# S5 input projection with its features on partitions, turned into chunk layout by DMA

## The chip, the cores and the metric

The kernel runs on one core of one Trainium2 chip. The metric is the device time of one execution in microseconds (us). Three executions of the kernel before took 1419.96, 1421.19 and 1413.05 us, a median of 1419.96 us.

## The reference, cut to what matters

Two layers process 512 prompt tokens and 64 sample tokens, 576 in all, of width 1024. Each layer is a token mixer, a normalization, a mixture of experts and another normalization. The change lies in the mixer of the second layer, a group-wise complex state-space layer (S5) with 64 groups of 16 channels and 64 complex states a group:

```
u = x @ w_in                                   # 576 x 1024 by 1024 x 1024
bu = einsum('gpc,blgc->blgp', B_bar, u)        # per group, in chunks
states = linear_scan(A_bar, bu, s)             # complex recurrence over the tokens
y = einsum('gcp,blgp->blgc', C, states).real + d * u
z = gelu(y) @ w_out                            # 1024 x 2048
out = val * sigmoid(gate)                      # val, gate = halves of z
```

The kernel treats eight tokens as one chunk. A chunk of one group is a vector of 8 x 16 = 128 numbers (token in chunk, channel), and there are 72 chunks (64 of the prompt, 8 of the sample).

## The kernel before, in words

Everything is written out by hand: each engine has its own list of instructions, and the lists wait for each other through semaphores. The weights are read as fp32 and split by ScalarE (`whi`) and VectorE (`wlo`) into a high and a low part, and each large product is three matmuls (`mm3`, lines 2556 to 2558).

The stage of the change stands between the experts of the first layer and the output projection of the second. Its steps, in the order in which they feed each other:

- `combine_dve` and `combine_act` add the two experts' rows to each of five token tiles (four of 120 tokens, one of 96) and normalize them, about 6.8 us of VectorE a tile. `x_transpose` (TensorE) turns a tile to features on partitions, and `x_hi` (ScalarE) and `x_lo` (VectorE) split it into `ft_hi` and `ft_lo`.
- `token_major` multiplies a tile by `w_in` with tokens on partitions, 2 x 24 matmuls of 512 columns. `u_out` (ScalarE) copies the result to `ub`, SyncE (`s5_sp`) stores it to the DRAM tensor `u_d` (`u_store`) and loads it back as `u72` with a chunk on each partition (`u_load`).
- When all of `u72` has landed, three copies on ScalarE and one on GpSimd regroup it into `u_g` (`by_group`), 64 transposes on TensorE and 16 copies on ScalarE turn it into `ut`: 128 partitions (token in chunk, channel), 64 groups, 72 chunks.
- Beside this VectorE builds two sets of tables. The W tables (`w_products`, 24 instructions in eight turns) are transposed by TensorE (`w_transposes`) into `wl`. The output tables (`o_turns`, nine turns of three instructions) become `ox` and need `ct` and `ctn`, which come from `craw`, sixteen small loads (`c_rows`).
- `x_products` multiplies `ut` by `wl`, in four quarters of the groups; ScalarE (`x_in`) drains each quarter into `zst`, VectorE joins the quarters (`join`, lines 1746 to 1750), steps the recurrence (lines 1768 to 1775) and fills the states between (`between`). ScalarE pads the states (`pad_states`) and TensorE computes `outputs`, transposes them, and the output projection follows with the chunks 2 to 5 of the weights (`load`, `s5_hi`, `s5_lo`).

SyncE issues all of the loads and stores of the stage from one list, in order; a wait there holds up all that is behind it. In `s5_sp` that order is: store 0, three tables, three spilled tiles of `xtok`, eight `c_rows`, store 1, load 0, eight `c_rows`, the other stores and loads, and so on.

Of the kernel before, what the change touches and what calls it, by code (L numbers as in the profile page):

```python
# [13 lines left out]
P = 128  # L14
# [45 lines left out]
def stream_kernel(nc, a, o):  # L60

    with ExitStack() as ctx:
# [483 lines left out]
        mixed = ((s("y"), NT), (s("y"), 4 * NT))  # L546
# [433 lines left out]
        def combine_dve(dve, link, l, behind=None):  # L980
# [15 lines left out]
            for i in range(NT):  # L996
                if l == 1 and i >= SUMMED:
                    dve.wait_ge(s("y"), 4 * NT + i - SUMMED + 1)
# [5 lines left out]
                if behind and i:  # L1004
                    behind(i - 1)
            if behind:
                behind(NT - 1)
# [37 lines left out]
        Z_AT, UT_AT = ar0, ar0 + SLOTS_Z * 2 * PAIRS * 4  # L1045
        SPAD_AT = UT_AT + G * NCH * 4
        UB_AT = RAW_AT[1]
# [5 lines left out]
        spad = [at(f"s5_spad{i}", [P, 2, QP, 2, NCH], SPAD_AT + 4 * 2 * QP * 2 * NCH * i) for i in range(2)]  # L1053
        QT = PAIRS // 4
        SPILLED = 3
        wt = [at(f"s5_wt{i}", [P, QT, CL, GC], w_at)
              for i, w_at in enumerate([Z_AT + 4 * QT * P * k for k in range(4)] + [YT_AT + 8 * CHUNK]
                                       + [XTOK_AT + 4 * D * k for k in range(SPILLED)])]
        wl = at("s5_w", [P, 2, PAIRS, P], W_AT)
        u_g = at("s5_ug", [P, G, CL, GC], W_AT)  # L1060
        mm_ = at("s5_m", [P, G, P], W_AT)
        craw = at("s5_craw", [P, 2, 4, P], UB_AT + 8192)
        u72 = at("s5_u", [P, CL, D], YT_AT)
        ct = at("s5_ct", [P, 2, PAIRS, GC], CH_AT)
        ctn = at("s5_ctn", [P, 2, PAIRS, GC], CH_AT + 4096)
# [1675 lines left out]
```

## Time and profile before

| | |
|---|---|
| runs | 1413.05 to 1421.19 us, median 1419.96 us |
| profiled execution, own time | 1421.67 us |
| its span | 1420.1 us |
| TensorE busy | 1253.0 us, 88% |
| VectorE busy | 995.9 us, 70% |
| ScalarE busy | 715.7 us, 50% |
| GpSimd busy | 128.3 us, 9% |
| mean granted clock of TensorE | 0.928 of full speed |

The span is the time of the profiled execution from the first to the last thing in the trace; the execution's own time is 1.57 us longer. A busy share is an average over the whole span; the stage of the change lies from about 701 to 917 us and looks quite different from the rest.

### The profile page before, as it was taken

Reading aid. Unit: us, or ns where it says so; the run is one execution under the profiler, and the core shown is the slowest. Engines: PE = TensorE matmul, PEld = TensorE weight load, DVE = VectorE, ACT = ScalarE, POOL = GpSimd, SP = SyncE. Lnnn points to the kernel's source line nnn. Section 1 sums busy time; section 2 is a strip of 40 time slices with the busy share of each in tenths; the row PEclk is TensorE's granted clock in tenths of the full one; section 3 lists DMA queues with packets and bytes.
Section 4 is the critical chain, followed back from the end, with each engine's and each line's share of the span. In section 5 each row is a group of like instructions: output and inputs, shape, how many; then the busy total and the mean of one; then the engine's idle time right before and its main releaser. Section 6 shows DMA issues by size and latency. Waiting matters only on the chain.

```text
span 1420.1 us, 17320 instructions
## 1 busy us (share of the span) xinstructions
PE 1253.0 (88%) x6833; PEld 968.1 (68%) x6833; DVE 995.9 (70%) x1060; ACT 715.7 (50%) x644; POOL 128.3 (9%) x191
## 2 busy tenths in 40 slices
PE   6999999698889999999389476899978999999975
PEld 5898889577457677767267376777854777777752
DVE  5885654766757887789587895433365688888857
ACT  4653322311357777777320565622353777777750
POOL 2000000000310000000400110000004000000012
PEclk9999998599899999999789697999989999999997
DMA  9633010162689999998726235441047899999937
GB/s 265 225 84 91 15 64 6 27 211 91 237 290 379 382 389 389 377 387 321 225 59 160 46 66 46 151 178 60 1 178 262 304 410 387 401 386 389 381 117 199
DMA packets 80860, 306.57 MB, mean 216 GB/s; under 512 B 23534, under 2 KB 41578, under 8 KB 68314
## 3 DMA queue, kind: packets, MB, share of 16 engines
q1 hardware_dynamic: 65058, 251.61, 49.9%
q0 software_dynamic: 15744, 54.18, 12.1%
q8 instruction: 38, 0.62, 0.2%
q14 instruction: 20, 0.16, 0.0%
HBM read 267.00 MB, written 36.41 MB: 214 GB/s over the span
## 4 chain that ended last, share of the span: by engine, by line
PE 70%; DVE 17%; DMA 4%; ACT 4%; issue 3%; SPq 2%; POOL 1%; DVEq 0%; ACTq 0%; POOLq 0%
PE ps L2556 19%; PE ps L2557 18%; PE ps L2558 18%; PE ps L821 2%; PE ps L1952 2%; PE ps L846 2%; DVE wlo L753 1%; ACT whi L656 1%; DMA raw<-in_w_in_ab 1%; PE ps L2669 1%; PE ps L1950 1%; DVE hf L2448 1%; PE ps L2667 1%; PE ps L865 1%; DMA ygat<-yg,slot 1%
## 5 line engine op out<-in xcount | busy, mean ns | idle before, releaser
L753 DVE TENSOR_TENSOR wlo<-raw,whi 128x4096 fp32r<-128x4096 f32 x92 | 405.1, 4422 | 121.9 <-ACT whi L656 121.3
L656 ACT ACTIVATE whi<-raw 128x4096 fp32r<-128x4096 f32 x92 | 332.9, 3626 | 57.8 <-DMA raw<-in_moe_w_gate 24.2
L2556 PE MATMUL ps<-whi,xet_lo 128*96 128x512 f32 x528 | 212.5, 402 | 11.3 <-issue 11.1
L2558 PE MATMUL ps<-whi,xet_hi 128*96 128x512 f32 x528 | 208.7, 395 | 0.0
L2557 PE MATMUL ps<-wlo,xet_hi 128*96 128x512 f32 x528 | 208.6, 395 | 0.0
L2556 PE MATMUL ps<-ft_hi,wlo 128*128 128x288 f32 x384 | 120.7, 314 | 3.4 <-DVE wlo L2298 3.4
L2556 PEld LDWEIGHTS ps<-whi,xet_lo 128*96 128x96 f32 x528 | 87.0, 165 | 51.4 <-issue 17.7
L2558 PE MATMUL ps<-ft_hi,whi 128*128 128x288 f32 x384 | 118.0, 307 | 0.0
L2557 PE MATMUL ps<-ft_lo,whi 128*128 128x288 f32 x384 | 117.9, 307 | 0.0
L2558 PEld LDWEIGHTS ps<-whi,xet_hi 128*96 128x96 f32 x528 | 85.7, 162 | 37.0
L2557 PEld LDWEIGHTS ps<-wlo,xet_hi 128*96 128x96 f32 x528 | 85.9, 163 | 34.6 <-issue 1.1
L2556 PE MATMUL ps<-whi,yt_lo 128*120 128x512 f32 (+1 forms) x240 | 97.3, 406 | 13.6 <-DVE yt_lo L2493 7.8
L2556 PE MATMUL ps<-whi,ht_lo 128*96 128x512 f32 x240 | 96.4, 402 | 0.0
L2557 PE MATMUL ps<-wlo,yt_hi 128*120 128x512 f32 (+1 forms) x240 | 96.1, 400 | 0.0
L2558 PE MATMUL ps<-whi,yt_hi 128*120 128x512 f32 (+1 forms) x240 | 95.9, 399 | 0.0
L2558 PE MATMUL ps<-whi,ht_hi 128*96 128x512 f32 x240 | 94.8, 395 | 0.0
L2557 PE MATMUL ps<-wlo,ht_hi 128*96 128x512 f32 x240 | 94.6, 394 | 0.0
L2556 PEld LDWEIGHTS ps<-ft_hi,wlo 128*128 128x128 f32 x384 | 77.1, 201 | 5.1 <-issue 4.0
L2557 PEld LDWEIGHTS ps<-ft_lo,whi 128*128 128x128 f32 x384 | 77.0, 200 | 0.3
L2558 PEld LDWEIGHTS ps<-ft_hi,whi 128*128 128x128 f32 x384 | 76.7, 200 | 0.0
L2556 PEld LDWEIGHTS ps<-whi,yt_lo 128*120 128x120 f32 (+1 forms) x240 | 43.7, 182 | 27.0 <-DVE yt_lo L2493 8.6
L1810 DVE TENSOR_TENSOR sg<-sg,ps 120x512 f32<-120x512 f32 (+1 forms) x10 | 6.9, 686 | 70.9 <-ACT sg L1512 70.9
(467 smaller groups left out, 2134.6 us busy)
## 6 DMA issues: line engine op xcount, KB each, us to landing
raw<-in_moe_w_gate SPq DMA_DIRECT2D x32, 2048.0 KB, 9.6
raw<-in_moe_w_up SPq DMA_DIRECT2D x32, 2048.0 KB, 9.7
raw<-in_moe_w_down SPq DMA_DIRECT2D x32, 2048.0 KB, 11.8
yg<-ysb POOLq DMA_DIRECT2D x32, 384.0 KB, 8.8
xe<-xg POOLq DMA_DIRECT2D x28, 384.0 KB, 8.3
raw<-in_w_in_ab SPq DMA_DIRECT2D x16, 512.0 KB, 6.5
raw<-in_w_out_s SPq DMA_DIRECT2D x4, 2048.0 KB, 8.6
xg<-zeros POOLq DMA_DIRECT2D x4, 1536.0 KB, 13.5
```

What stands on the lines that cost most here:

```text
L656: sa.activation(whi[q][:], raw[home][:], ACT.Copy).then_inc(s(f"hi{q}" + L), 1)
L753: v.tensor_tensor(wlo[q][:], raw[home][:], whi[q][:].bitcast(F32), ALU.subtract).then_inc(s(f"lo{q}" + L), 1)
L821: ins = te.matmul(ps[0:CAP, 2 + half, :], onehot[e][0:n, i, :], xtok[0:n, i, 512 * half:512 * half + 512], start=(i == 0), stop=(i == NT - 1))
L846: ins = te.transpose(ps[:, 4 + k // 4, P * (k % 4):P * (k % 4) + CAP], xe[0:CAP, k:D:KT], ident[0:CAP, 0:CAP])
L865: ins = te.transpose(ps[:, 6, P * k:P * k + CAP], hx[0:CAP, k:F_EXP:4], ident[0:CAP, 0:CAP])
L1950: te.matmul(out, ut[:, g_, :], mm_[:, g_, :], start=True, stop=False)
L1952: ins = te.matmul(out, spad[(i // 2) % 2][:, ri, pair % QP, b, :], ox[:, ri, 1:CL + 1, pair, :], start=False, stop=(ri == 1))
L2448: link(v.reciprocal(f_[:], hp[:]))
L2556: te.matmul(out, l_lo, r_hi, start=first, stop=False)
L2557: te.matmul(out, l_hi, r_lo, start=False, stop=False)
L2558: return te.matmul(out, l_hi, r_hi, start=False, stop=last)
L2667: te.matmul(out, srn[:, q - 1, :] if q < NQ_P else s_in[:], ha_q[:, QUAD * q:QUAD * q + QUAD], start=True, stop=False)
```

## The change

The projection is computed with 128 features on partitions and 288 tokens in a matmul (`u_product`, 16 products of 24 matmuls: eight feature tiles for the first half of the tokens, then eight for the second). It starts when the first three token tiles are split, and their splits stand behind the third normalization in VectorE's list. `u_out` copies each product to `ub`, now one buffer for all features, with the token in the chunk ahead of the chunk. SyncE stores a feature tile (8 groups) whole, and then loads it back with eight DMAs, one for each token in the chunk, straight into 16 partitions of `ut`. A DMA moves 16 x 8 pieces of 72 numbers, 288 bytes each; there are 64 of them. `u72`, `u_g`, the regrouping copies, the 64 transposes and the 16 copies out of PSUM are gone.

The output tables have eight turns in place of nine: the powers are 1 to 8 in place of 0 to 7 and an extra turn, and the power 0 is a copy of `ct` by ScalarE. The memory of the stage is laid out anew: `ut`, `zst`, `spad`, the W tables, `ct`, `ctn` and `craw` change places, four tiles of `xtok` are spilled to DRAM in place of three, the tables are all loaded ahead of the spill, and `c_rows` waits until the spill has landed. Chunk 2 of the output weights is loaded to another buffer; chunk 3 waits until all eight outputs are computed (six before), and chunk 4 no longer waits for the split of chunk 2.

```diff
+        UT_AT = SB0
+        Z_AT = SPL_AT[0]
         QP = 8
-        W_AT = SPAD_AT + 2 * 2 * QP * 2 * NCH * 4
-        CH_AT = W_AT + PAIRS * 2 * P * 4
+        SPAD_N = 4 * 2 * QP * 2 * NCH
+        HOLE_AT = UT_AT + G * NCH * 4
+        SPAD_AT = [Z_AT + SLOTS_Z * 2 * PAIRS * 4, HOLE_AT]
...
+        craw = at("s5_craw", [P, 2, 4, P], x_home[3])
+        ub = at("s5_u", [P, KT, CL, NCH], ub_at)
...
+        pf = at("s5_pf", [P, 2, CL, PAIRS], PF_AT)
...
-        split_slot = [1, 0, 0, 1, 2, 0]
+        split_slot = [1, 0, 1, 2, 0, 1]
...
+        raw_z = at("raw_z", [P, CHUNK], Z_AT)
+        raw_of = [raw[1], raw[0], raw_z, raw[1], raw[0], raw[1]]
...
-                    sp_.wait_ge(s("lo_done"), s5_split(c - 2, 1))
+                    sp_.wait_ge(s("lo_done"), s5_split(3 if c == 5 else 1, 1))
...
+            def u_store(m):
+                sp_.wait_ge(s("ub"), KT + m + 1)
+                sp_.dma_start(u_d[m], ub[:, m]).then_inc(s(f"u_out{m % 2}"), 16)
+
+            def u_load(m):
+                sp_.wait_ge(s(f"u_out{m % 2}"), 16 * (m // 2) + 16)
+                rows = u_d[m].rearrange("(g c) s n -> s c g n", c=GC)
+                for st in range(CL):
+                    sp_.dma_start(ut[GC * st:GC * st + GC, 8 * m:8 * m + 8, :], rows[st]).then_inc(s("ut"), 16)
+
+            sp_.wait_ge(s("ub"), 1)
             table(bb_pr[:], "bb", "pr")
             table(pole24[:].rearrange("p l k r a -> p (l k r a)"), "pole24", "pole24")
             table(s0dk[:], "s0", "dk")
+            table(pf[:].rearrange("p r s a -> p (r s a)"), "pf", "pf")
+            sp_.wait_ge(s("ln_x"), 2 * NT)
+            table(pole1[:].rearrange("p k r a -> p (k r a)"), "pole1", "pole1")
             sp_.wait_ge(s("s5_par"), PAR_A)
-            sp_.wait_ge(s("ln_x"), 2 * NT)
             for i in range(SPILLED):
                 sp_.dma_start(x_d[P * i:P * i + TILES[i][1]], xtok[0:TILES[i][1], i, :]).then_inc(s("s5_par"), 16)
+            sp_.wait_ge(s("s5_par"), PAR_OUT)
+            sp_.wait_ge(s("x_split"), 2 * NT)
             c_rows(0, "re")
-            u_store(1)
-            u_load(0)
             c_rows(1, "im")
-            for i in range(2, NT):
-                if i == NT - 1:
...
+            u_store(0)
+            for m in range(1, KT):
+                u_store(m)
+                u_load(m - 1)
+            u_load(KT - 1)
+
+            sp_.wait_ge(s("s5_fill"), 16)
+            sp_.wait_ge(s("o_c"), 2 * O_TURNS)
+            sp_.wait_ge(s("s5a"), 8)
...
-            sp_.wait_ge(s("y_mm"), 6)
+            sp_.wait_ge(s("y_mm"), 8)
             load(3)
+            sp_.wait_ge(s("w_landed0"), count[0] + 32)
...
-            return ox[:, r_, 0:CL, pairs], (c_of(ct), p_of(0)), (c_of(ctn), p_of(1))
...
+            return ox[:, r_, 1:CL + 1, pairs], (c_of(ct), p_of(0)), (c_of(ctn), p_of(1))
...
         Z_STEPS = NC_P >> LEVELS
-        O_ORDER = (0, 2, 4, 6, 1, 3, 5, 7, 8)
-        O_TURNS = 9
+        O_ORDER = (0, 2, 4, 6, 1, 3, 5, 7)
...
+                half, m = i // KT, i % KT
...
-                              ACT.Copy).then_inc(s("ub"), 1)
+                act.wait_ge(s("comb"), 4 if m == KT - 1 else 3)
+                n2 = HALF // CL
+                sa.activation(ub[:, m, :, n2 * half:n2 * half + n2],
+                              ps[:, i % 4, 0:HALF].rearrange("p (n s) -> p s n", s=CL), ACT.Copy).then_inc(s("ub"), 1)
...
             def behind_norm(i):
-                if i == NT - 1:
-                    u_out(0)
+                for j in {3: (0, 1, 2), 4: (3, 4)}.get(i, ()):
+                    u_out(j)
                 x_hi(i)
 
             combine_act(act, 0, behind_norm)
-            u_out(1)
-
-            for i in range(2, NT):
+            for i in range(5, N_U - 1):
                 u_out(i)
 
+            act.wait_ge(s("s5_par"), PAR_OUT)
             act.wait_ge(s("s5_pt"), 2)
             for part, at_, sign in ((0, ct[:, 0], 1.0), (1, ct[:, 1], -1.0), (1, ctn[:, 0], -1.0), (0, ctn[:, 1], -1.0)):
                 ins = sa.activation(at_.rearrange("p a b -> p (a b)"), ps[:, 5 + part, :], ACT.Copy, scale=sign)
...
-            act.wait_ge(s("u72"), 16 * NT)
-            for i in range(3):
-                dst, src = by_group(i)
-                sa.activation(dst, src, ACT.Copy).then_inc(s("ug_act"), 1)
-
+            u_out(N_U - 1)
+            act.wait_ge(s("y"), Y_U)
             act.wait_ge(s("s5_par"), PAR_A)
             sa.activation(dk[:], s0dk[:, 2 * PAIRS:3 * PAIRS], ACT.Copy)
             sa.activation(zst[:, S_AT].rearrange("p a b -> p (a b)"), s0_in, ACT.Copy).then_inc(s("s5a"), 1)
-            for i in range(G // 4):
-                act.wait_ge(s("s5_fill"), i + 1)
-                sa.activation(ut[:, 4 * i:4 * i + 4, :].rearrange("p g n -> p (g n)"), ps[:, 1 + i % 4, 0:4 * NCH],
-                              ACT.Copy).then_inc(s("s5_drain"), 1)
+            act.wait_ge(s("s5a"), 6)
+            sa.activation(ox[:, :, 0], ct[:], ACT.Copy).then_inc(s("s5a"), 1)
...
-            combine_dve(dve, link, 0, x_lo)
+
+            def behind_norms(i):
+                for j in {2: (0, 1, 2), NT - 1: (3, 4)}.get(i, ()):
+                    x_lo(j)
+            combine_dve(dve, link, 0, behind_norms)
...
                 if p == 0:
                     dve.wait_ge(s("s5a"), 6)
-                    dve.wait_ge(s("s5_par"), PAR_B)
+                    dve.wait_ge(s("y"), Y_U)
                     dve.wait_ge(s("w_m"), W_ALL)
...
+            def u_product(i):
+
+                half, m = i // KT, i % KT
+                tk, cols = slice(HALF * half, HALF * half + HALF), slice(P * (m % 4), P * (m % 4) + P)
+                slot_ = split_slot[m // 4]
+                whc = whi_s5[slot_][:].rearrange("p (k n) -> p k n", n=512)
+                wlc = wlo_s5[slot_][:].rearrange("p (k n) -> p k n", n=512)
+                if i >= 4:
+                    pe.wait_ge(s("ub"), i - 3)
+                pe.wait_ge(s("x_split"), NT + (3 if half == 0 else NT))
+                for k in range(KT):
+                    if half == 0 and m % 4 == 0 and k in (0, KT // 2):
+                        pe.wait_ge(s("lo_done"), s5_split(m // 4, k // (KT // 2)))
+                    ins = mm3(ps[:, i % 4, 0:HALF], whc[:, k, cols], wlc[:, k, cols],
+                              ft_hi[:, k, tk], ft_lo[:, k, tk], k == 0, k == KT - 1)
+                ins.then_inc(s("y"), 1)
...
-            x_transpose(0)
-            for i in range(NT):
-                if i == NT - 1:
-
+            for i in range(3):
+                x_transpose(i)
+            for i in range(N_U):
+                u_product(i)
+                if i in (2, 4):
+                    x_transpose(3 + (i == 4))
+                if i == N_U - 4:
...
-                if i >= 2:
-                    pe.wait_ge(s("ub"), i - 1)
-                pe.wait_ge(s("x_split"), NT + i + 1)
-                token_major(i, i, (1, 0), 0, 2 * i + 1 if i < 2 else None)
-                if i < 2:
-                    x_transpose(2 * i + 2)
-            pe.wait_ge(s("ub"), NT)
-            pe.wait_ge(s("s5a"), 7)
-            for i in range(G // 4):
-                if i % 4 == 0:
-                    pe.wait_ge(s("ug_act" if i < 12 else "ug_pool"), i // 4 + 1 if i < 12 else 1)
-                if i >= 4:
-                    pe.wait_ge(s("s5_drain"), i - 3)
-                for j in range(4):
-                    g_ = 4 * i + j
-                    ins = te.transpose(ps[:, 1 + i % 4, NCH * j:NCH * j + NCH], u_g[0:NCH, g_].rearrange("n t c -> n (t c)"),
-                                       ident[0:NCH, 0:NCH])
-                ins.then_inc(s("s5_fill"), 1)
...
             def x_products(quarter):
-                pe.wait_ge(s("s5_drain"), 16 + 4 * quarter + 4)
+                pe.wait_ge(s("s5_drain"), 4 * quarter + 4)
+                if quarter == 0:
+                    pe.wait_ge(s("ut"), 16 * CL * KT)
```

The list of SyncE around the stores and loads of `u` (`u_d` is the DRAM tensor, `s_ut` the tile `ut`, `s_u` is `u72` before and `ub` in the change) was, before:

```order
L1229 DMA x_d<-xtok 120x1024 x2
L1206 DMA s_craw<-in_s_c_re 128x1x64 x8
L1214 DMA u_d<-ub_255 120x1024 [waits ub]
L1219 DMA s_u<-u_d 15x8192 [waits u_out0]
L1206 DMA s_craw<-in_s_c_im 128x1x64 x8
L1214 DMA u_d<-ub_254 120x1024 [waits ub]
L1219 DMA s_u<-u_d 15x8192 [waits u_out1]
```

The same place of SyncE's list in the change:

```order
L1235 DMA x_d<-xtok 120x1024 x3
L1211 DMA s_craw<-in_s_c_re 128x1x64 [waits x_split,s5_par]
L1211 DMA s_craw<-in_s_c_re 128x1x64 x7
L1211 DMA s_craw<-in_s_c_im 128x1x64 x8
L1218 DMA u_d<-s_u 128x576 [waits ub] x2
L1224 DMA s_ut<-u_d 16x8x72 [waits u_out0]
L1224 DMA s_ut<-u_d 16x8x72 x7
L1218 DMA u_d<-s_u 128x576 [waits ub]
L1224 DMA s_ut<-u_d 16x8x72 [waits u_out1]
L1224 DMA s_ut<-u_d 16x8x72 x7
```

All sixteen `c_rows` now stand ahead of the first store, and eight loads follow each store.

TensorE ahead of the first state products (`s_wt` the W tables, `s_w` is `wl`, `s_ug` is `u_g`) had before, the last group of transposes of `u_g` and the first of W:

```order
L1883 MATMUL ps<-ident,s_ug 128x72 [waits s5_drain]
L1883 MATMUL ps<-ident,s_ug 128x72 x3
L1893 MATMUL ps<-ident,s_wt_183 128x128 [waits s5_drain,w_m]
L1893 MATMUL ps<-ident,s_wt_183 128x128 x3
L1893 MATMUL ps<-ident,s_wt_183 128x128 [waits s5_drain]
```

and in the change, the last transposes of the second quarter of W and the first state products:

```order
L1880 MATMUL ps<-ident,s_wt_186 128x128 [waits s5_drain,w_m]
L1880 MATMUL ps<-ident,s_wt_186 128x128 x3
L1880 MATMUL ps<-ident,s_wt_186 128x128 [waits s5_drain]
L1880 MATMUL ps<-ident,s_wt_186 128x128 x3
L1896 MATMUL ps<-s_ut,s_w 64x72 [waits ut,s5_drain]
L1896 MATMUL ps<-s_ut,s_w 64x72 x15
```

The transposes of W no longer stand behind those of `u_g`, and the wait for the loads of `ut` stands at the first state product.

## Rows read from the trace of the kernel before

**Rows 1.** Windows of the stage: us, busy time of each engine, granted clock, DMA

```profile
core 0: us, PE busy (x) PEld busy (x) DVE busy (x) ACT busy (x) POOL busy (x), PEclk, DMA share, GB/s
784.00:800.00 16.00, 0.00 (x0) 0.00 (x0) 14.46 (x12) 5.15 (x6) 2.59 (x1) 0.55 0.54 97
```

**Rows 2.** Timeline of DVE: start us, us, line, operation, idle time before

```profile
701.10 1.28 DVE L989 SCALAR_TENSOR_TENSOR xtok<-ygat,gate,xtok 120x1024 f32<-120x1024 f32 x1 [5.82 <-DMA ygat<-yg,slot]
707.90 1.28 DVE L989 SCALAR_TENSOR_TENSOR xtok<-ygat,gate,xtok 120x1024 f32<-120x1024 f32 x1
725.68 0.16 DVE L308 RECIPROCAL lnmv<-lnmv 120x1 f32<-120x1 f32 x1 [4.36 <-ACT lnmv L290]
742.91 2.27 DVE L1664 TENSOR_TENSOR ft_lo<-ps,ft_hi 128x480 fp32r<-128x480 f32 x4
785.44 1.23 DVE L1715 TENSOR_TENSOR s_o<-s_ct,s_pf 128x1024 f32<-128x1024 f32 x1 [8.47 <-ACT s_ctn L1405]
819.96 1.49 DVE L1746 TENSOR_TENSOR s_jtmp<-s_z,s_pole 128x608 f32<-128x608 f32 x2
```

**Rows 3.** Timeline of ACT, same columns

```profile
796.25 5.51 ACT L1411 ACTIVATE s_ug<-s_u 72x2048 f32<-72x2048 f32 x3 [10.85 <-DMA s_u<-u_d]
802.88 7.61 ACT L1418 ACTIVATE s_ut<-ps 128x288 f32<-128x288 f32 x16 [0.85 <-PE ps L1883]
916.27 7.31 ACT L1347 ACTIVATE whi<-raw 128x2048 fp32r<-128x2048 f32 x4
```

**Rows 4.** Timeline of PE, same columns

```profile
76.39 0.30 PE L2558 MATMUL ps<-ft_hi,whi 128*128 128x288 f32 x1
76.53 0.29 PE L2556 MATMUL ps<-ft_hi,wlo 128*128 128x288 f32 x1
810.15 3.34 PE L1893 MATMUL ps<-ident,s_wt 128*128 128x128 f32 x16
813.84 1.06 PE L1893 MATMUL ps<-ident,s_wt 128*128 128x128 f32 x8 [0.34 <-ACT s_w L1427]
816.24 1.22 PE L1907 MATMUL ps<-s_ut,s_w 128*64 128x72 f32 x32
```

**Rows 5.** Timeline of SP's DMA issues: start us, us taken by the issue, count

```profile
273.35 0.42 SPq L1182 DMA_DIRECT2D q_dt<-in_s_log_dt  x1
749.50 2.32 SPq L1229 DMA_DIRECT2D x_d<-xtok  x3
751.86 6.48 SPq L1206 DMA_DIRECT2D s_craw<-in_s_c_re  x8
759.36 6.04 SPq L1206 DMA_DIRECT2D s_craw<-in_s_c_im  x8
844.00 22.66 SPq L1254 DMA_DIRECT2D s_m<-s_k  x32
```

**Rows 6.** Source and tile views: issue durations in ns, min/median/max

```profile
L1206 SPq DMA_DIRECT2D s_craw<-in_s_c_re x8: 596/597/1340, 751.9 to 757.7; - x8
L1214 SPq DMA_DIRECT2D u_d<-ub x5: 319/481/1573, 741.6 to 783.5; - x5
```

**Rows 7.** Windows over line 1254's DMAs, columns as in rows 1

```profile
844.00:850.00 6.00, 5.35 (x49) 5.08 (x47) 5.28 (x22) 2.35 (x4) 0.00 (x0) 1.00 0.72 96
862.00:868.00 6.00, 3.10 (x15) 3.13 (x16) 5.76 (x11) 5.39 (x7) 0.00 (x0) 0.50 1.25 88
```

**Rows 8.** DMA view: issues, count, KB each, median us from issue to landing

```profile
raw<-in_w_out_s SPq DMA_DIRECT2D x4, 2048.0 KB, 8.6
u_d<-ub SPq DMA_DIRECT2D x4, 480.0 KB, 4.8
x_d<-xtok SPq DMA_DIRECT2D x3, 480.0 KB, 4.6
s_m<-s_k SPq DMA_DIRECT2D x4, 112.0 KB, 4.7
s_pole<-tab_d SPq DMA_DIRECT2D x1, 64.0 KB, 2.5
```

More of the change, by code:

```diff
@@ L1003, in combine_dve @@
                 ln_norm(dve, link, f"ffn{l}", i)
[L1004 to L1007, printed above, removed]
+                if behind:
+                    behind(i)
         def combine_act(act, l, behind=None):
@@ L1145, in stream_kernel @@
         wlo_s5 = [wlo[0], wlo[1], at("wlo3", [P, CHUNK], FT_AT + 4 * CHUNK, F32R)]
-        split_slot = [1, 0, 0, 1, 2, 0]
+        split_slot = [1, 0, 1, 2, 0, 1]
         raw_slot = [1, 0, 0, 1, 0, 1]
-        ub = [at(f"ub{i}", [P, D], UB_AT + 4096 * i) for i in range(2)]
-        u_d = nc.dram_tensor("u_d", (T, D), F32, kind="Internal").ap()
+        raw_z = at("raw_z", [P, CHUNK], Z_AT)
+        raw_of = [raw[1], raw[0], raw_z, raw[1], raw[0], raw[1]]
+        assert 4 * CHUNK <= SPAD_AT[0] - Z_AT
+        u_d = nc.dram_tensor("u_d", (KT, P, CL, NCH), F32, kind="Internal").ap()
         wis = a["w_in_s5"][0].rearrange("(k p) n -> p k n", p=P)
@@ L1271, in pairs_half @@
             return slice(PAIRS // 2 * half, PAIRS // 2 * half + PAIRS // 2)
-        def by_group(i):
-            return (u_g[0:NCH, 16 * i:16 * i + 16].rearrange("n g t c -> n t g c"),
-                    u72[0:NCH, :, 256 * i:256 * i + 256].rearrange("n t (g c) -> n t g c", c=GC))
         def o_turn(t):
@@ L1326, in s5_pool @@
                 pool.wait_ge(s("s5_pool"), 2 + half)
-                pool.wait_ge(s("s5_drain"), 32 + 4 * half + 4)
+                pool.wait_ge(s("s5_drain"), 16 + 4 * half + 4)
                 pairs = pairs_half(half)
@@ L1330, in s5_pool @@
                                 ).then_inc(s("s5_pool"), 1)
-            g.memset(spad[0][:], 0.0).then_inc(s("s5_pool"), 1)
             pool.wait_ge(s("o_c"), 2 * O_TURNS)
-            g.memset(spad[1][:], 0.0).then_inc(s("s5_pool"), 1)
+            for i in range(2):
+                g.memset(spad[i][:], 0.0).then_inc(s("s5_pool"), 1)
             ln_gains_after(pool)
@@ L1701, in o_place @@
             def o_place(p):
-                t = O_ORDER[p]
-                return o_turn(t) if t < 8 else o_last()
+                return o_turn(O_ORDER[p])
             def o_products(p):
@@ L1838, in x_transpose, with token_major @@
                         ins.then_inc(s("xt"), 1)
-            def token_major(i, j, slots, first_chunk, between=None, route=False):
+            def u_product(i):
[13 more added lines that the diff above has]
+                ins.then_inc(s("y"), 1)
+            def token_major(i, j, slots, first_chunk, route=False):
                 t0, n = TILES[i]
                 for half in range(2):
-                    if half and between is not None:
-                        x_transpose(between)
                     if half and route:
```

126 lines of the change are left out of this document (49 added, 77 removed).

## The prediction

> **What bounds the kernel now.** I read the windows first, for where TensorE stands still, then the timelines of the engines in that place, then the issues of SyncE, since the change hands it the most new work. From 784 to 800 us TensorE does nothing and its granted clock falls to 0.55 of full speed [rows 1]. The timelines say why. VectorE starts the output tables at 785.44, after an idle of 8.47 us, and is with them until the first join of the states at 819.96 [rows 2]. ScalarE idles 10.85 us until `u72` has landed, regroups it from 796.25, and drains the transposes of `u_g` into `ut` from 802.88 for 7.61 us [rows 3]. The transposes of W come from 810.15 and the first state products at 816.24 [rows 4]. So two paths meet within a microsecond: the output tables end just as the first quarter of states is ready. A gain needs both to be shorter. After 819.96 VectorE has no gap until the recurrence is done, so that **all that counts is when the joins start, and how fast the next quarters follow**.
>
> **What is removed.** The landing wait, the regrouping, 64 transposes and 16 drains: the path to `ut`. One output turn goes, too: 27 instructions take 819.96 - 785.44 = 34.5 us [rows 2], 1.28 each, so 24 take 30.7.
>
> **The projection.** A token tile takes 707.90 - 701.10 = 6.8 us of VectorE [rows 2], so three are done at 721.5. Then three splits follow (four instructions in 2.27 us [rows 2], so six in 3.4), and about 1.4 us pass until the third tile is turned, whose PSUM banks the first split frees (my estimate, since the turn begins only then): the products start at 726.3, while before the first tile's product began behind the first tile's split. There are 16 x 24 = 384 matmuls of 288 columns, one each 0.13 us at full clock (76.53 - 76.39, rounded [rows 4]; I use 0.132), 50.7 us. Turning the last tiles and `craw`, and a start at the lower clock, add some 5 us: the end is near 782, in time for the output tables. These end at 782 + 30.7 = 813, or 7 us sooner than now. The idle of 4.36 us in the third normalization [rows 2] goes, but returns in part in the fifth, whose root stands on ScalarE behind three copies of products; it ends near 742, as now (its split is at 742.91 [rows 2]).
>
> **SyncE's list.** This sets when `ut` is there, and each step waits for the one before:
> - The last table can be loaded once the tiles are normalized, 742. It is issued in 0.42 us [rows 5] and lands in 2.5 [rows 8]: 744.9.
> - Four spills: three were issued in 2.32 us [rows 5], so four in 3.1; landing 4.6 [rows 8]: 752.6.
> - Sixteen `c_rows`, 6.48 + 6.04 us [rows 5]: 765.1. They land before the thirteenth product is done, so TensorE doesn't wait.
> - Store 0 is issued (0.5) and lands in 4.8 [rows 8]: 770.4.
> - 64 loads, and six more stores between them. A store cost from 0.32 to 1.57 us to issue [rows 6]; I take 1.0, 6 us in all.
> - The last load lands 4.7 us after its issue, as DMAs of short pieces did [rows 8].
>
> The price of one load's issue is the open one. No row shows this shape. The cheap end is a DMA of 32 pieces, 0.42 us, 0.46 from start to start [rows 5]; the dear end is `c_rows`, 128 pieces of 256 bytes, 0.60 bare [rows 6], 0.64 with its gap, and (6.48 + 6.04) / 16 = 0.78 with the stalls in it [rows 5]. By pieces the loads are like `c_rows`, also 128; by their simple destination, whole rows of a partition, like the cheap ones. I take the middle of the bare prices, 0.55: 64 x 0.55 = 35.2 us. Then `ut` is there at 770.4 + 35.2 + 6 + 4.7 = **816.3**, when the first state products stood before (816.24).
>
> **What follows `ut`.** TensorE has been idle since it turned the first two quarters of W, some 25 us, and after the shorter idle now its clock was low when work came back: 16 transposes of W took 3.34 us at 810.15, 8 took 1.06 at 813.84 [rows 4]. The state products then start at the lower of its two levels, 1.2 GHz in place of 2.4. A quarter is two times the 1.22 us of rows 4; at half clock 2.5 us more. The W transposes of the third quarter, behind them, take about 0.9 us more, before the second quarter's products. ScalarE and VectorE then keep the pace they have. The shift of the joins is 816.3 - 816.24 + 2.5 + 0.9 = 3.4 us late.
>
> **The output weights.** Chunk 3 is now loaded after the last output, two outputs later, and chunk 4 beside it. A load lands in 8.6 us [rows 8]; ScalarE splits chunk 2 meanwhile, 916.27 and 3.7 us on (half of 7.31 [rows 3]), with its output copies ahead of that. Issued some 3.5 us ahead of 916.27 (one more copy of outputs and two of transposes lie between), chunk 3 lands at 921.4, where ScalarE could take it at 919.9: hidden by the first half of TensorE's product unless the two loads share the bandwidth; 0 to 1.4 us, I take 0.5. All else I cost at nothing: `x_done`, K products, recurrence and outputs are the same instructions in the same order. The copy of power 0 (ScalarE, about a microsecond) is hidden by ScalarE's wait for `ut`; if `ut` came early it would cost its microsecond.
>
> **The sum.** 1421.67 (profiled execution) + 3.4 + 0.5 = 1425.6, say **1426 us**. The profiled execution stands 1.7 us above the median of the runs, 1419.96; my forecast is 0.4% above that median, which a measurement can hardly tell from it: I count 1% either way, 1405.8 to 1434.2, as no change.
>
> **The rivals.**
> - **Cheap loads.** If a load is issued for 0.46 and a store for 0.5, `ut` is there at 770.4 + 29.4 + 3 + 4.7 = 807.5, and the joins start 8.7 - 3.4 = 5.3 us sooner; the tables, at 813, allow 7. Time 1416.4. For it speaks the simple destination; against it that both rows of short pieces in three dimensions (`c_rows` and `s_m`) cost 0.6 or more.
> - **SyncE as the bound, slower than before.** With the 0.78 of `c_rows` the loads take 50 us, `ut` comes at 831.1, the joins 18.3 us late: 1440. With the bare 0.64 it is 822.1 and 1431.3. It decides from 12 us of shift on, `ut` at 824.9, a price of (824.9 - 770.4 - 6 - 4.7) / 64 = 0.685 us. For it: every stall in SyncE's issues above came among large transfers, and stores of 295 KB stand between the loads.
> - **The 16 DMA engines as the bound.** The 32 DMAs of line 1254 move 256 pieces each, 8192 in all and 288 bytes on average, as many as the new loads (64 x 128). They were issued in 22.66 us [rows 5] at a DMA share from 0.72 to 1.25 [rows 7], engines nearly full. So the engines need about 24 us for that, hidden in 35 us of issue. The Trainium skill (DMA: Bandwidth & Descriptors, Specifications) speaks against this change: it wants pieces of 512 bytes or more for line rate, below which the transfer reads, modifies and writes. By that rule, if it doubled the engines' work to 48 us, `ut` would come at 823.1 and the time be 1432; the row of line 1254 has such pieces and already holds what they cost, so I give this 0.03, part of the chance of the bound above.
> - **The change misses the path.** It can't: the wait for `ut` stands at the first state product.
>
> **How the numbers follow.** Loads from 0.5 to 0.64: 1423 to 1431, chance 0.50 (0.48 no change, 0.02 slower). Cheap loads: 0.22 (0.19 no change, 0.03 faster, with a fast run). SyncE above 0.685 or the engines as bound: 0.23, slower. Something unseen that frees more, as the whole idle of TensorE: 0.05, faster. Sum: faster 0.08, no change 0.67, slower 0.25. The range that holds 8 in 10 goes from 1414 (cheap loads, a little under) to 1440 (the stalled price); the likeliest case alone is 1422 to 1432.
>
> **What would show it.** In the changed trace: 64 issues of `s_ut<-u_d` with a median of 0.5 to 0.6 us; the first store near 765 and the first load near 770; ScalarE's first drain of states 1 us after the last landing, near 818; the first state products at twice the 1.22 us; VectorE idle from about 813 to 822. I am wrong if the loads' median is under 0.46 or over 0.68, if `craw` lands so late that TensorE waits ahead of its transposes, or if the gap between the last output and the first output-projection matmul grows past 10 us.

## The result, and the profile after

The changed kernel took a median of 1410.26 us (12 executions, 1407.02 to 1414.87), the kernel before 1420.15 us in the same sessions: a ratio of 0.9937, with a 95% interval from 0.9923 to 0.9951. So it is 0.6% faster, where 0.4% slower was forecast, and it lies under the range. The profiled execution took 1411.97 us, its span is 1410.4 us. One execution of a kernel of the experiments (the change with `ut` by quarters) took 1952.58 us at a mean granted clock of 0.657, and is left out of that kernel's median.

Almost all of the difference arises between the first norm (the first instruction of `combine_dve`) and the first join. That stretch was 819.63 - 701.10 = 118.53 us before [rows 2] and is 109.42 us now. The 819.63 is the first of two short memsets that stand at once ahead of the join at 819.96. There the tables ended and the first quarter of states was drained at almost the same time (VectorE's timeline of the kernel before, then ScalarE's):

```profile
819.63 0.22 DVE L1757 MEMSET s_z<- 128x192 f32 x1
```

```profile
818.43 1.10 ACT L1435 ACTIVATE s_z<-ps 128x128 f32<-128x128 f32 x8 [0.32 <-PE ps L1907]
```

The timeline of VectorE in the changed kernel (start us, us, line, operation, idle time before):

```profile
700.26 1.28 DVE L991 SCALAR_TENSOR_TENSOR xtok<-ygat,gate,xtok 120x1024 f32<-120x1024 f32 x1 [6.15 <-DMA ygat<-yg,slot]
...
780.60 1.23 DVE L1703 TENSOR_TENSOR s_o<-s_ct,s_pf 128x1024 f32<-128x1024 f32 x1 [7.45 <-PE ps L2548]
...
782.91 2.07 DVE L1703 TENSOR_TENSOR s_o<-s_ct,s_pf 128x1024 f32<-128x1024 f32 x1
...
807.21 2.48 DVE L1709 TENSOR_TENSOR s_o<-s_o,s_otmp 128x1024 f32<-128x1024 f32 x2
809.68 0.22 DVE L1742 MEMSET s_z<- 128x192 f32 x1
...
810.01 1.49 DVE L1731 TENSOR_TENSOR s_jtmp<-s_z,s_pole 128x608 f32<-128x608 f32 x2
```

The tables now start at 780.60, when the projection is done, take 29.1 us, and the join follows without a gap. What waits for `ut` is on the other two engines. TensorE:

```profile
798.95 4.11 PE L1896 MATMUL ps<-s_ut,s_w 128*64 128x72 f32 x64 [12.28 <-DMA s_ut<-u_d]
...
909.68 0.75 PE L2546 MATMUL ps<-whi,yt_lo 128*120 128x512 f32 x1 [5.75 <-DVE wlo L1509]
```

and ScalarE, the four drains of the first quarter of states, and later the chunks of the output weights:

```profile
800.21 0.60 ACT L1420 ACTIVATE s_z<-ps 128x128 f32<-128x128 f32 x4 [12.86 <-PE ps L1896]
...
803.10 0.60 ACT L1420 ACTIVATE s_z<-ps 128x128 f32<-128x128 f32 x4 [0.36 <-PE ps L1896]
...
905.30 3.71 ACT L1338 ACTIVATE whi<-raw_z 128x2048 fp32r<-128x2048 f32 x2
912.23 3.72 ACT L1338 ACTIVATE whi<-raw 128x2048 fp32r<-128x2048 f32 x2 [3.22 <-DMA raw<-in_w_out_s]
919.80 3.73 ACT L1338 ACTIVATE whi<-raw 128x2048 fp32r<-128x2048 f32 x2 [3.85 <-DMA raw<-in_w_out_s]
```

`ut` is there at 798.9, not at 816.3, and the first quarter is drained at 803.7, 6 us before VectorE asks for it. So **the two paths that met within a microsecond no longer meet**: the output tables alone stand before the joins. The windows show TensorE mostly idle and at the lower level of its clock when the states begin (0.50 of 2.4 GHz), and VectorE busy through all of it:

```profile
core 0: us, PE busy (x) PEld busy (x) DVE busy (x) ACT busy (x) POOL busy (x), PEclk, DMA share, GB/s
784.00:800.00 16.00, 3.18 (x34) 2.78 (x36) 15.86 (x14) 2.71 (x6) 0.00 (x0) 0.71 0.47 102
796.00:802.00 6.00, 3.05 (x50) 3.08 (x52) 5.93 (x6) 1.20 (x8) 0.00 (x0) 0.50 0.20 33
```

SyncE's list, on which the forecast rested (start us, us taken by the issues, count):

```profile
739.90 0.32 SPq L1214 DMA_DIRECT2D s_pole<-tab_d  x1
741.68 3.66 SPq L1235 DMA_DIRECT2D x_d<-xtok  x4
749.85 5.23 SPq L1211 DMA_DIRECT2D s_craw<-in_s_c_re  x8
755.12 5.07 SPq L1211 DMA_DIRECT2D s_craw<-in_s_c_im  x8
760.23 1.02 SPq L1218 DMA_DIRECT2D u_d<-s_u  x2
762.54 4.80 SPq L1224 DMA_DIRECT2D s_ut<-u_d  x8
767.38 0.43 SPq L1218 DMA_DIRECT2D u_d<-s_u  x1
767.86 3.81 SPq L1224 DMA_DIRECT2D s_ut<-u_d  x8
...
789.44 7.80 SPq L1224 DMA_DIRECT2D s_ut<-u_d  x16
```

The prices of one issue, from the source view (ns: min/median/max):

```profile
L1211 SPq DMA_DIRECT2D s_craw<-in_s_c_re x8: 596/597/740, 749.9 to 754.5; - x8
...
L1224 SPq DMA_DIRECT2D s_ut<-u_d x64: 303/431/1582, 762.5 to 796.8; - x64
```

and the DMA view (issues, KB each, median us from issue to landing):

```profile
u_d<-s_u SPq DMA_DIRECT2D x8, 288.0 KB, 2.3
s_ut<-u_d SPq DMA_DIRECT2D x64, 36.0 KB, 1.9
```

A load is issued in 0.431 us, 3.81 / 8 = 0.476 from start to start, and lands in 1.9 us. A store lands in 2.3 us.

### The profile page after: what moved, and what is told of

The parts are those of the page before. It is cut to its first block, busy times and chain, and to the rows that moved or that the text cites. A ratio compares the mean times of both kernels' runs of the same rounds, so it can differ in the third digit from the quotient of the medians.

```text
span 1410.4 us, 17554 instructions
## 1 busy us (share of the span) xinstructions
PE 1236.4 (88%) x6913; PEld 966.5 (69%) x6913; DVE 990.8 (70%) x1057; ACT 707.0 (50%) x637; POOL 126.9 (9%) x190
## 4 chain that ended last, share of the span: by engine, by line
PE 62%; DVE 18%; DMA 9%; ACT 6%; issue 3%; POOL 1%; SPq 1%; ACTq 0%; DVEq 0%; POOLq 0%
PE ps L2546 16%; PE ps L2547 16%; PE ps L2548 16%; DMA raw<-in_moe_w_gate 6%; DVE wlo L755 4%; ACT whi L658 4%; PE ps L823 2%; PE ps L1942 2%; DMA raw<-in_w_in_ab 1%; PE ps L848 1%; PE ps L2659 1%; PE ps L1940 1%; DVE hf L2438 1%; DMA ygat<-yg,slot 1%; PE ps L2657 1%
## 5 line engine op out<-in xcount | busy, mean ns | idle before, releaser
L2546 PE MATMUL ps<-ft_hi,wlo 128*128 128x288 f32 x512 | 158.9, 310 | 4.7 <-DVE wlo L2288 3.4
L2547 PE MATMUL ps<-ft_lo,whi 128*128 128x288 f32 x512 | 155.5, 304 | 0.0
L2548 PE MATMUL ps<-ft_hi,whi 128*128 128x288 f32 x512 | 155.0, 303 | 0.0
L2546 PEld LDWEIGHTS ps<-ft_hi,wlo 128*128 128x128 f32 x512 | 101.0, 197 | 6.9 <-issue 4.2
L2547 PEld LDWEIGHTS ps<-ft_lo,whi 128*128 128x128 f32 x512 | 100.9, 197 | 0.3
L2548 PEld LDWEIGHTS ps<-ft_hi,whi 128*128 128x128 f32 x512 | 100.5, 196 | 0.0
```

The source lines that it names most:

```text
L2546: te.matmul(out, l_lo, r_hi, start=first, stop=False)
L2547: te.matmul(out, l_hi, r_lo, start=False, stop=False)
L2548: return te.matmul(out, l_hi, r_hi, start=False, stop=last)
```

## The experiments

The theory after the result: the joins start at the later of two ends, the output tables and the first quarter of states; before, both ended at 819.6; the change took 15 us from the path of `ut` and its drains (818.43 + 1.10 before, 803.10 + 0.60 now), so that the tables bind, and these became 9 us earlier, both counted from the first norm. Rivals: `ut` still sets the joins; the missing ninth turn alone is the gain; a load's price goes by its pieces. The times below are medians of 4 to 12 executions. The ratios stand against the kernel before on the same chip (medians of 1418.4 to 1420.2 us); they are given as recorded with their intervals, and differ by up to 0.0023 from the quotients of the medians. For each profile I give the stretch from the first norm to the first memset ahead of the joins, since executions reach the first norm at any time from 695.6 to 701.1 us.

| kernel | median us | ratio to before (interval) | stretch us |
|---|---|---|---|
| before | 1420.15 | 1 | 118.53 |
| before, eight turns | 1418.81 | 0.9991 (0.9975 to 1.0008) | 119.57 |
| the change, nine turns | 1413.41 | 0.9958 (0.9935 to 0.9980) | 113.11 |
| the change | 1410.26 | 0.9937 (0.9923 to 0.9951) | 109.42 |
| the change, 32 `c_rows` | 1410.35 | 0.9933 (0.9910 to 0.9957) | 109.40 |
| the change, 128 loads | 1434.16 | 1.0088 (1.0055 to 1.0121) | 133.17 |
| the change, `ut` by quarters | 1409.03 | 0.9919 (0.9895 to 0.9944) | 110.24 |
| tables by half | 1404.04 | 0.9895 (0.9875 to 0.9916) | 104.52 |
| and `ut` early | 1403.96 | 0.9897 (0.9880 to 0.9913) | 102.11 |
| and W tables early | 1402.08 | 0.9878 (0.9860 to 0.9895) | 103.06 |
| and `ut` by quarters | 1398.96 | 0.9855 (0.9832 to 0.9878) | 99.86 |

**Twice as many loads.**

```diff
                 for st in range(CL):
-                    sp_.dma_start(ut[GC * st:GC * st + GC, 8 * m:8 * m + 8, :], rows[st]).then_inc(s("ut"), 16)
+                    for h_ in range(2):
+                        sp_.dma_start(ut[GC * st:GC * st + GC, 8 * m + 4 * h_:8 * m + 4 * h_ + 4, :],
+                                      rows[st][:, 4 * h_:4 * h_ + 4]).then_inc(s("ut"), 16)
...
-                    pe.wait_ge(s("ut"), 16 * CL * KT)
+                    pe.wait_ge(s("ut"), 16 * CL * KT * 2)
```

> The changed kernel with each load of `ut` split into two, 128 DMAs of 64 pieces in place of 64 of 128. Theory (SyncE's list sets when `ut` is there, a load costs by the DMA, 0.48 us from start to start): 64 more issues are 30.7 us, `ut` at about 829 in place of 798.9. The joins now stand behind the output tables at 810.0, some 6 us behind the first quarter's drains (803.7), so the time grows by about 24 us, to 1434. Rival (a load costs by its pieces): half the price for half the pieces, `ut` and the time unchanged, 1410.

Measured 1434.16 us, 24 us more than the change. A load of half the pieces costs the same to issue, and VectorE stands ahead of the joins for the drains of the states (the tile view, then VectorE's timeline, of this kernel):

```profile
L1225 SPq DMA_DIRECT2D s_ut<-u_d x128: 303/426/1266, 763.7 to 827.3; - x128
```

```profile
700.81 1.28 DVE L991 SCALAR_TENSOR_TENSOR xtok<-ygat,gate,xtok 120x1024 f32<-120x1024 f32 x1 [5.24 <-DMA ygat<-yg,slot]
...
833.98 0.22 DVE L1744 MEMSET s_z<- 128x192 f32 x1 [23.35 <-ACT s_z L1422]
```

0.426 us for 64 pieces, 0.431 for 128: **the price here, for loads in 16 partitions, is by the DMA, not by the piece**. The run also shows the rival of SyncE as the bound at work, with twice the DMAs in place of twice the price.

**Another shape for `c_rows`.**

```diff
-                c_src = a[f"s5_c_{nm}"][0].rearrange("(q j b) c p -> q b j c p", b=2, j=8)
-                for qq in range(4):
+                c_src = a[f"s5_c_{nm}"][0].rearrange("(q j b) c p -> j b c q p", b=2, j=8)
+                for j in range(8):
                     for b in range(2):
-                        sp_.dma_start(craw[:, ri, qq, 64 * b:64 * b + 64], c_src[qq, b]).then_inc(s("s5_bc"), 16)
+                        sp_.dma_start(craw[16 * j:16 * j + 16, ri, :, 64 * b:64 * b + 64], c_src[j, b]).then_inc(s("s5_bc"), 16)
...
-                    pe.wait_ge(s("s5_bc"), 16 * 16)
+                    pe.wait_ge(s("s5_bc"), 16 * 32)
```

> The changed kernel with `craw` loaded by 32 DMAs of 16 partitions x 4 x 64 numbers, in place of 16 DMAs of 128 partitions x 64. Two questions. Price: if what made `c_rows` dear (0.60 us) is its 128 partitions, the 32 cost 0.43 each, about 15.4 us in all where the 16 took 10.3, and `ut` is there 5 us later; if it is the source or the 256-byte piece, 0.60 each and 9 us later. Time: by the theory that the output tables bind and `ut` has some 6 us to spare, a shift of 5 us changes nothing (within 0.5 us of 1410), one of 9 us costs 2 to 3; by the rival that `ut` still sets the joins, the time grows by the whole shift, to 1415 or 1419.

```profile
L1211 SPq DMA_DIRECT2D s_craw<-in_s_c_re x16: 337/426/437, 745.2 to 752.2; - x16
L1211 SPq DMA_DIRECT2D s_craw<-in_s_c_im x16: 425/426/427, 752.6 to 759.6; - x16
```

The same source in the same 256-byte pieces costs 0.426 us in place of 0.597 once a DMA goes to 16 partitions. So neither the source nor the size of the piece made `c_rows` dear. What did is not settled: these DMAs have 64 pieces and 16 partitions, the others 128 and 128, and the stores, from 128 partitions but in long pieces, were issued in 0.43 too. The state products came 798.77 - 695.58 = 103.2 us after the first norm in place of 798.95 - 700.26 = 98.7, 4.5 us later, and the time did not change (1410.35, a stretch of 109.40): `ut` has room.

**The ninth turn given back, to the change.**

```diff
-        O_ORDER = (0, 2, 4, 6, 1, 3, 5, 7)
-        O_TURNS = 8
+        O_ORDER = (0, 2, 0, 4, 6, 1, 3, 5, 7)
+        O_TURNS = 9
```

> The changed kernel with one output turn done twice, so that VectorE has nine turns of tables again and all else is as in the change. Theory (the tables bind the joins since `ut` comes early): three more instructions of 1.21 us, 3.6 us slower, 1414. Rival (`ut` still sets the joins, the tables have room): no change, 1410.

Measured 1413.41, 3.15 us more than the change's median, and the stretch is 3.69 longer:

```profile
697.15 1.28 DVE L991 SCALAR_TENSOR_TENSOR xtok<-ygat,gate,xtok 120x1024 f32<-120x1024 f32 x1 [5.34 <-DMA ygat<-yg,slot]
...
810.26 0.22 DVE L1742 MEMSET s_z<- 128x192 f32 x1
```

The intervals of the two ratios overlap, so it is the profile that carries this: the tables are three instructions longer, and there is still no idle ahead of the memset. The tables bind, in this profile.

**The ninth turn taken away, before.** The same kernel as before but for the powers 1 to 8 and the copy of power 0:

```diff
-            return ox[:, r_, 0:CL, pairs], (c_of(ct), p_of(0)), (c_of(ctn), p_of(1))
...
+            return ox[:, r_, 1:CL + 1, pairs], (c_of(ct), p_of(0)), (c_of(ctn), p_of(1))
...
-        O_ORDER = (0, 2, 4, 6, 1, 3, 5, 7, 8)
-        O_TURNS = 9
+        O_ORDER = (0, 2, 4, 6, 1, 3, 5, 7)
+        O_TURNS = 8
...
-            v.tensor_copy(tab_pf, pw[:, :, 0:CL, :])
+            v.tensor_copy(tab_pf, pw[:, :, 1:CL + 1, :])
...
+            act.wait_ge(s("s5a"), 6)
+            act.wait_ge(s("s5_par"), PAR_B)
+            sa.activation(ox[:, :, 0], ct[:], ACT.Copy).then_inc(s("s5a"), 1)
             act.wait_ge(s("u72"), 16 * NT)
```

> The kernel before with eight output turns as in the change (powers 1 to 8, and the power 0 as a copy by ScalarE); the projection, the round trip of `u` and the memory are as they were. Theory (two paths met: the last table ended at 819.62 and the first quarter of states was drained at 819.53): the tables alone gain 0 to 0.5 us, 1420. Rival (the missing turn alone is the larger part of the gain): 3.6 us or more faster, 1416.

```profile
696.46 1.28 DVE L989 SCALAR_TENSOR_TENSOR xtok<-ygat,gate,xtok 120x1024 f32<-120x1024 f32 x1 [5.48 <-DMA ygat<-yg,slot]
...
816.03 0.22 DVE L1751 MEMSET s_z<- 128x192 f32 x1 [3.11 <-ACT s_z L1433]
```

No gain: the last table now ends at 812.9, and what the tables gave up comes back as 3.11 us of waiting for the states. (These were drained 119.5 us after the first norm, 1.0 later than before; why stays open.) **The same turn is worth nothing where `ut` is the other path, and 3.7 us of the stretch where it is not**: shorter tables alone gain nothing, as the prediction had it.

**The wait for `ut` cut into quarters, in the change.** Each quarter of the state products waits for the loads that it reads (the last two for theirs together), and the joins wait for the stores of `u`, whose memory they use:

```diff
-                if quarter == 0:
-                    pe.wait_ge(s("ut"), 16 * CL * KT)
+                pe.wait_ge(s(U_SEM[quarter][0]), U_SEM[quarter][1])
...
```

> The changed kernel with the wait for the loads of `ut` cut into parts: a quarter of the state products waits only for the 16 loads that it reads (the last two quarters for their 32), so that the first quarter's products start behind the transposes of W, near 787 in place of 798.9, and the drains are spread over ScalarE's idle. Theory (the output tables alone set the joins): no change, 1410, within 0.5 us. Rival (the `ut` path still counts, if only by the pace of the later quarters): 2 us or more faster.

```profile
698.80 1.28 DVE L991 SCALAR_TENSOR_TENSOR xtok<-ygat,gate,xtok 120x1024 f32<-120x1024 f32 x1 [5.46 <-DMA ygat<-yg,slot]
...
809.04 0.22 DVE L1747 MEMSET s_z<- 128x192 f32 x1
```

```profile
786.74 1.10 ACT L1423 ACTIVATE s_z<-ps 128x128 f32<-128x128 f32 x8
```

The first drain (the second view, ScalarE's) is at 786.74 in place of 800.21, 13 us earlier, and the stretch is not shorter; 1409.03 against 1410.26 is no change, and the intervals of the ratios overlap. An earlier `ut` alone gains nothing in the change.

**The tables earlier.** The change writes the tables over the split tokens and so waits for the whole projection. Here these are kept by halves of the tokens, and the first four turns need only the first half's products; `ct` and `ctn` are copied one product earlier:

```diff
+        fs_hi = [at(f"fs_hi{h_}", [P, KT, HALF], FT_AT + 8 * KT * HALF * h_, F32R) for h_ in range(2)]
+        fs_lo = [at(f"fs_lo{h_}", [P, KT, HALF], FT_AT + 8 * KT * HALF * h_ + 4 * KT * HALF, F32R) for h_ in range(2)]
...
+                    dve.wait_ge(s("y"), NT + KT)
+                    dve.wait_ge(s("w_m"), W_ALL)
+                if p == 4:
                     dve.wait_ge(s("y"), Y_U)
-                    dve.wait_ge(s("w_m"), W_ALL)
...
```

> The changed kernel with the split tokens kept by halves of 288 tokens, so that the first half's memory is free once the first eight products are done, and the first four output turns are written there without waiting for the end of the projection; `ct` and `ctn` are copied one product earlier. Theory (the output tables bind, and they only wait for the projection to end): VectorE loses its idle of 7.45 us ahead of the tables, they end at about 802.5 in place of 809.7, and `ut` binds next, its first quarter drained at 803.7: 6 us faster than the change, 1404. Rival (the joins' start is not what sets the end, later steps give the gain back): less than 3 us, 1407 or more.

Measured 1404.04. The tables' idle is gone, and `ut` is next, as forecast:

```profile
697.39 1.28 DVE L991 SCALAR_TENSOR_TENSOR xtok<-ygat,gate,xtok 120x1024 f32<-120x1024 f32 x1 [5.48 <-DMA ygat<-yg,slot]
...
801.91 0.22 DVE L1755 MEMSET s_z<- 128x192 f32 x1 [1.46 <-ACT s_z L1431]
```

**And `ut` early.**

```diff
-        craw = at("s5_craw", [P, 2, 4, P], x_home[3])
+        craw = at("s5_craw", [P, 2, 4, P], UT_AT + G * NCH * 4 - 4096)
...
+        U_ORDER = [(0, m) for m in range(KT - 1)] + [(1, 0), (1, 1), (0, KT - 1)] + [(1, m) for m in range(2, KT)]
...
+            c_rows(0, "re")
+            c_rows(1, "im")
             sp_.wait_ge(s("ub"), 1)
```

> The same, and `ut` made early as well: `craw` is loaded into the last 4 KB of `ut` ahead of everything else, and two products of the second half stand ahead of the last one of the first half, so that the loads begin at about 756.5 in place of 762.5 and `ut` is there near 793. Theory: with the tables at 802.5 binding again, only 1 to 1.5 us more than by the tables alone, 1403. Rival (`ut` was what bound): 6 us more, 1398.

```profile
697.64 1.28 DVE L992 SCALAR_TENSOR_TENSOR xtok<-ygat,gate,xtok 120x1024 f32<-120x1024 f32 x1 [6.00 <-DMA ygat<-yg,slot]
...
799.75 0.22 DVE L1757 MEMSET s_z<- 128x192 f32 x1
```

The idle of 1.46 us is gone and the stretch is 2.4 shorter, but 1403.96 cannot be told from 1404.04: the time leaves this step open, the profile shows the tables binding.

**And the W tables early.** `pole1` is loaded with the spill, so that the tables need not wait for it:

```diff
+            sp_.wait_ge(s("s5_par"), PAR_A)
             table(pole1[:].rearrange("p k r a -> p (k r a)"), "pole1", "pole1")
-            sp_.wait_ge(s("s5_par"), PAR_A)
...
-                for j in {2: (0, 1, 2), NT - 1: (3, 4)}.get(i, ()):
+                for j in {2: (0, 1, 2), NT - 1: (3,)}.get(i, ()):
...
                     w_products(t)
+                    if t == 1:
+                        x_lo(4)
```

> The same, and VectorE's other idle ahead of the tables filled: the W tables begin before the last token tile is split (3.75 us of idle at 741.0 in the changed kernel) and do not wait for `pole1`. Theory (VectorE's own work from the norms to the joins is the bound): tables end near 799, joins near 799.5 in place of 810.0, 10 us faster than the change, 1400. Rival (with 25 us of `ut` path gone, the first quarter's drains or GpSimd's share of the memory port take over): 1403, as without this step.

```profile
698.01 1.28 DVE L992 SCALAR_TENSOR_TENSOR xtok<-ygat,gate,xtok 120x1024 f32<-120x1024 f32 x1 [5.99 <-DMA ygat<-yg,slot]
...
801.07 0.22 DVE L1760 MEMSET s_z<- 128x192 f32 x1 [3.19 <-ACT s_z L1433]
```

A miss: 1402.08, where 1400 was expected, and not to be told from the 1403.96 of the version before. The tables end at 797.9, a microsecond ahead of the 799 expected, but the drains of the states end at 801.0 and bind. The rival was right that the first quarter's drains take over. Counted from the first norm, the tables end 2.2 us earlier than in the version before, and the state products begin 1.5 us later (796.2 - 698.0 = 98.2 in place of 794.4 - 697.6 = 96.7), so that 3.19 us of waiting stand there now. I had worked out `ut` near 793 for the version before and not worked it out again.

**And `ut` by quarters**, the same edit as above in this version:

> The version with all three steps (tables by half, `ut` early, W tables begun before the last split), and the same wait by quarters. There VectorE stood 3.19 us ahead of the joins, for the first quarter's drains. Theory: this idle goes, and nothing else, 3 us faster than that version, 1399. Rival (the joins of the second quarter wait next, or the tables run longer beside the earlier products): less than 1 us, 1401 to 1402.

```profile
697.85 1.34 DVE L992 SCALAR_TENSOR_TENSOR xtok<-ygat,gate,xtok 120x1024 f32<-120x1024 f32 x1 [6.19 <-DMA ygat<-yg,slot]
...
797.71 0.22 DVE L1765 MEMSET s_z<- 128x192 f32 x1
```

The 3.19 us are gone, the time is 1398.96. The edit that was worth nothing in the change is worth 3 us here, where `ut` binds: 3.20 of the stretch and 3.12 between the medians, though the intervals of the two ratios overlap. This version beats both kernels, 1.45% under the one before; VectorE now has 0.78 us of idle left between the last split and the joins.

## Why the prediction was wrong, point by point

- **Two paths, a gain needs both**: right as far as the runs reach. Shorter tables alone gained nothing in the kernel before, an earlier `ut` alone gained nothing in the change. No run gave the kernel before an earlier `ut` alone: the change with nine turns is still some 6 us faster than before, since its tables start 4.0 us earlier and take 1.4 us less apart from the ninth turn, so that both of its paths are shorter.
- **The projection**: right. It was to run from 726.3 to near 782; its first product was at 725.2 and the tables waited for its last until 780.6 [the timeline above]; 0.84 us of what it came early lies ahead of the stage, whose first norm stood at 701.10 before and 700.26 after.
- **The tables, 30.7 us, end at 813**: near. 24 instructions took 29.1, and they ended at 809.7. The 1.28 us apiece, from 34.5 us of 27, was too dear: two of those had been stretched to 2.91 and 1.96 us (the last section shows them), the longer one beside the regrouping copy on GpSimd, which is gone. Now one is stretched, the 2.07 us at 782.91. The tables' end moved by 4.0 us of earlier start since the first norm, 3.7 of the ninth turn and 1.4 of the rest: 9.1 of the stretch's 9.1 us.
- **SyncE's list, `ut` at 816.3**: this is the step that failed. It came at 798.9, 17.4 us sooner. The first load was issued at 762.5 and not at 770.4, 7.9 us: the `c_rows` began at 749.9 in place of 752.6 (2.7), since the fifth norm ended sooner and the last table was issued at 739.9 in place of 742 (2.1), and this load took 1.8 us in place of 2.9 (1.1), while the spill took 8.2 in place of 7.7 (0.5 the other way); the sixteen took 10.3 us in place of 12.5, since the stalls of the trace before did not come again (2.2); and from the first store's issue to the first load's passed 2.3 us, where I had 5.3 with the landing of stores of 480 KB [rows 8], while these hold 288 KB (3.0). Loads and stores together took 797.2 - 762.5 = 34.7 in place of 41.2, 6.5 us: 0.476 a load and 0.43 a store in place of 0.55 and 1.0. The last landing took 1.7 in place of 4.7, 3.0 us. All of these terms but the spill were too dear, and so the errors added up; the cheap rival, which made the range's low end, changed the issues alone and kept the dear landings. The forecast had the joins 3.4 us late and they came 9.9 early (810.01 after 819.96): 10.4 of these 13.3 us are this list, since without it the forecast tables, at 813, allowed 7, and 3 are the tables' own earlier end. The rest of the miss lies in the base of the sum, 1421.67, which is 1.5 above the median of 1420.15, and in the output weights below.
- **The price of a load's issue, 0.55**: wrong. The median is 0.431, under the 0.46 that the prediction named as the point where it would be wrong. The 0.55 is called the middle of the bare prices, but those are 0.42 and 0.60, with a middle of 0.51; it is the middle of 0.46 and 0.64, from start to start, for which 0.476 was measured. Of the two nearest rows the cheap one was right, and the split of the loads shows that counting the pieces, my reason for going to the middle, was the wrong measure.
- **Half clock, 3.4 us**: it came, but smaller, and it no longer lay on the path. After 12.28 us of idle TensorE was at 0.50 when the states began, and the 64 products of the first quarter took 4.11 us, where two times 1.22 [rows 4] plus 2.5, that is 4.9, had been forecast. From the first state product to the second quarter's first drain passed 806.70 - 798.95 = 7.75 us in place of 822.01 - 816.24 = 5.77: 2.0 us more, where 3.4 had been forecast. With the drains done 6 us early it cost nothing.
- **The output weights, 0.5 us**: no cost came. ScalarE waited 3.22 us for chunk 3 and 3.85 for chunk 4, but the first matmul of the output projection stands 5.75 us behind the last transposes, as before (5.78, below), and 10.97 us earlier. Nor did the waits hold up what follows: the second product of the projection is drained 933.84 - 909.68 = 24.16 us behind that matmul, where it was 945.32 - 920.65 = 24.67 before.

```profile
920.65 0.75 PE L2556 MATMUL ps<-whi,yt_lo 128*120 128x512 f32 x1 [5.78 <-DVE wlo L1524]
```

- **Cheap loads**, the rival of 0.22: the right direction. It gave 1416.4 since it changed the issue and kept the landings and the list's start, so that `ut` at 807.5 still bound; even with `ut` out of the way the tables at 813 would have held it to 1421.67 - 7 = 1414.7. With the end they had, 809.68 against 819.62, it is 1421.67 - 9.94 = 1411.7, and the profiled execution took 1411.97. That the two agree so well is in part luck, as the last point shows.
- **The 16 DMA engines as the bound**: not seen. The windows above have a DMA share of 0.47 while the loads run, 8192 pieces of 288 bytes in 35 us. The issue was slower than the engines, as half the pieces in a DMA did not make it faster. The Trainium skill (DMA: Bandwidth & Descriptors, Specifications) puts pieces under 512 bytes below line rate; the new loads did not drive the engines to where that would show. The DMAs of line 1254 did, in the kernel before: with pieces of 288 bytes on average they moved 88 GB/s at a DMA share of 1.25 [rows 7], where the experts' weights, by the page of that profile, went at some 390 GB/s at a share of 0.9, so there the trace agrees.
- **Behind the stage** the gain is not constant. It is 10.97 us at the start of the output projection, 11.5 where ScalarE splits the first weights of the second layer's experts (1055.18 before, 1043.70 after), 10.4 behind their last, and 9.7 at the end of the span. Among these experts ScalarE waited for weights still on their way from DRAM 21 times, 22.4 us in all, where it was 12 times and 12.9 us before. That these waits take the microsecond is not shown.

## What to carry to other kernels

Where two paths end together, work out the room of each as its own number and take the gain as the smaller; here one path gained 15 us and the other 9, and the steps after that were worth no more than the other path still allowed. A chain of serial DMA steps multiplies one doubt (issue, landing, stall) by its length: a range for it has to move all of the terms at once, not the most visible one. And a long wait for a whole transfer is worth cutting into the parts that are read, once it is what binds, and not before.

## What the runs showed of the hardware

- A load from DRAM in 16 partitions was issued by SyncE in 0.43 us (medians) with 128 pieces of 288 bytes, with 64 of 288 and with 64 of 256; 128 partitions x 64 numbers took 0.60 in the same list.
- VectorE's table instructions of 1.22 us were longer where one began while GpSimd was at work: 2.07 in the change, and in the kernel before 2.91 and 1.96 us. By the timelines of VectorE and of GpSimd of the kernel before, and of GpSimd in the change (the third view), each of the three ended 1.08 or 1.09 us behind the end of the GpSimd instruction: 799.96 and 798.87, 805.50 and 804.42, 784.98 and 783.89. So they look as if they had waited for its end and then run:

```profile
797.05 2.91 DVE L1721 TENSOR_TENSOR s_o<-s_o,s_otmp 128x1024 f32<-128x1024 f32 x1
...
803.54 1.96 DVE L1715 TENSOR_TENSOR s_o<-s_ct,s_pf 128x1024 f32<-128x1024 f32 x1
```

```profile
796.28 2.59 POOL L1311 COPY s_ug<-s_u 72x2048 f32<-72x2048 f32 x1 [17.44 <-DMA s_u<-u_d]
...
802.50 1.92 POOL L1318 TENSOR_TENSOR s_deye<-s_dk,s_eye 32x512 f32<-32x512 f32 x1
```

```profile
781.98 1.91 POOL L1307 TENSOR_TENSOR s_deye<-s_dk,s_eye 32x512 f32<-32x512 f32 x1
```

  That GpSimd is the cause is read from these times; no run took it away alone.
- In the last version TensorE's products and transposes are spread over 784 to 800 us, and the granted clock is 1.00 there, the level of 2.4 GHz, where its mean was 0.71 in the change. The window of that version:

```profile
core 0: us, PE busy (x) PEld busy (x) DVE busy (x) ACT busy (x) POOL busy (x), PEclk, DMA share, GB/s
784.00:800.00 16.00, 12.52 (x233) 10.72 (x233) 15.79 (x17) 12.38 (x58) 0.00 (x0) 1.00 0.40 83
```
